# Expert stage of its own: steps of 512 gate and up columns, one buffer for each weight, a pass's results turned in the next pass

## The chip, the cores and the metric

The kernel runs on one NeuronCore of a Trainium2 chip. The metric is the device time of one launch in microseconds. Matrix products run on TensorE (PE in the profile, PEld for its weight loads), elementwise work on VectorE (DVE) and ScalarE (ACT), gathers and scatters are issued by GpSimd (POOL), and most loads by SyncE (SP). Each engine works through its own instructions in program order. Engines wait for one another on semaphores.

## What is computed

A backbone of two layers over 1024 latent tokens of 1024 numbers. The first layer is attention with a gated mixer and a dense SwiGLU; the second is a pooling mixer and a mixture of experts. The change touches the experts alone:

```python
def _moe_swiglu(h, w_router, w_gate, w_up, w_down):
    tok = h.reshape(-1, D)
    logits = (tok @ w_router).astype(jnp.float32)
    top_val, top_idx = lax.top_k(logits, TOP_K)          # 2 of 8 experts
    weights = jax.nn.softmax(top_val, axis=-1)
    ...
    g = lax.ragged_dot(xs, w_gate, group_sizes)          # 1024 -> 3584
    u = lax.ragged_dot(xs, w_up, group_sizes)            # 1024 -> 3584
    y = lax.ragged_dot(jax.nn.silu(g) * u, w_down, group_sizes)   # 3584 -> 1024
    y = y * weights.reshape(-1)[order][:, None].astype(y.dtype)
    out = jax.ops.segment_sum(y, token_of, num_segments=n)
```

Inputs are float32. The kernel splits every operand into a rounded part (hi) and the rest (lo) and forms each product from three matmuls: hi by hi, hi by lo, lo by hi.

## The kernel before

**Passes.** A table made on the chip lists the passes of the expert stage: one expert and at most 512 of its tokens each. In this run there are nine. The token count, rounded up to 16, is the pass's width. Every engine holds one code body for each width, and at the end of a pass it loads the next width from the table and branches to that body (`each_width`, L2130 to L2172). The passes of this run have, in order, these widths: few (128 or less), 240, 352, 336, few, 336, 144, 304, 288.

**Three kinds of pass.** In a wide pass (over 256 tokens) weights are stationary, tokens move, and each block of 128 hidden columns takes 8 row blocks times three matmuls. In a narrow pass (144 to 256 tokens) the tokens' hi and lo parts stand side by side in one moving operand, so the product with the hi weights is one matmul (L2367) and that with lo another (L2368). VectorE then has to add the two halves out of PSUM (`add_gate`, `add_up`, L2782) before the silu. In a pass of few tokens the roles change: tokens are stationary and 256 weight columns move (L2483 to L2485); the down product moves 512 columns (L2518 to L2520).

**Chunks.** `expert_mlp_phase` (L1972) goes through the 3584 hidden columns of an expert in 14 chunks of 256, that is two blocks f = 0 and 1. All weights of a chunk have two buffers in SBUF, taken in turn. Per chunk SP loads 1 MB each of gate, up and down (L2202, L2204, L2210). ScalarE rounds each of them into hi (L2580), and VectorE subtracts to get lo, in place of the raw weights (L2770). PE's order in a chunk is gate 0, up 0, gate 1, up 1, and then the down product of the chunk before.

**PSUM.** Two banks hold gate results (one for each f), two hold up results, four hold down results. A gate bank may be written again when the silu of its last use is done (`pe.wait_ge(freed, ...)`); a narrow silu reads what `add_gate` has added.

**Elementwise chain of a block.** After gate: (narrow: `add_gate` on DVE) and silu on ACT (L2605). After up: (narrow: `add_up` on DVE), the product `whole` on DVE (L2806), rounding on ACT (`round_hidden`, L2614), the rest on DVE (`rest_hidden`, L2813). In a wide pass DVE also adds each down product to an accumulator (L2832); a narrow pass accumulates in PSUM.

**End of a pass.** The last down product has the transposes of the next pass's tokens between its blocks (L2356); ACT and DVE make the hi and lo tokens from them (L2626, L2629, L2838). Then PE transposes the pass's results (`turn_result`, L2462), only as many tiles of 128 tokens as the pass has, and ACT and DVE weigh them into `y_out` (L2726, L2981). Then each engine branches to the next body. A pass of few tokens has its results with tokens on partitions already and transposes none. GpSimd scatters the tiles with an indirect DMA (L3215). After the last pass an output phase normalizes the last rows and stores them.

**Loops.** Twelve of a pass's chunks run in a hardware loop whose body is two chunks, six turns.

Of the kernel before, what the change touches and what calls it, by code (L numbers as in the profile page):

```python
# [10 lines left out]
P = 128  # L11
D = 1024
# [16 lines left out]
FF_EXPERT = 3584  # L29
# [14 lines left out]
KD = D // P  # L44
TX = SEQ // P
TC = CTX_LEN // P
CHUNK_FF = 256
FB = CHUNK_FF // P
TOKENS = 512
TILES_PASS = TOKENS // P  # L50
# [8 lines left out]
WIDTHS = tuple(range(P, TOKENS + 1, ROUND))  # L59


MAX_PASSES = N_EXPERTS + (TOP_K * SEQ - N_EXPERTS) // TOKENS
# [39 lines left out]
def phase_semaphores(nc, ctx, phase):  # L102

    used = []

    def clear():
        nc.clear_and_free_semaphores(used)
        nc.all_engine_barrier(sem_only=True)

    def sem(name):  # L110
        used.append(nc.alloc_semaphore(f"{phase}_{name}"))
        return used[-1]

    ctx.callback(clear)
    return sem
# [2879 lines left out]
            each_width(dve, "dve", one_pass)  # L2995


def backbone(nc, a, tables, out):
    F, R, I = mybir.dt.float32, mybir.dt.float32r, mybir.dt.int32
    dram = dict(tables)  # L3000
# [4 lines left out]
    with outer:  # L3005
        outer.enter_context(nc.allow_non_contiguous_dma(reason="small vectors and tables, one number to a partition"))

        def sb(stack, n, s, d=F):
            return stack.enter_context(nc.sbuf_tensor(n, s, d))

        keep = {
            "ident": sb(outer, "ident", [P, P]),

            "ffn_cols": sb(outer, "ffn_cols", [P, 3, KD]),
            "moe_cols": sb(outer, "moe_cols", [P, 3, KD]),
            "weight": sb(outer, "weight", [P, TOP_K, TX]),
            "token_of": sb(outer, "token_of", [P, LISTED_TILES], I),
            "weight_of": sb(outer, "weight_of", [P, LISTED_TILES]),
            "row_now": sb(outer, "row_now", [P, TILES_PASS], I),
# [14 lines left out]
        with left:  # L3034
            keep["attn_cols"] = left.enter_context(nc.sbuf_tensor("attn_cols", [P, 4, KD], F))
            keep["c_silu"] = left.enter_context(nc.sbuf_tensor("c_silu", [P, 2, KD], F))
            with right:
                with tokens_side:
# [16 lines left out]
                    for name, shape, dtype in (("q_parts", [P, Q_HEADS, SEQ], R), ("k_parts", [P, 4, SEQ + CTX_LEN], R),  # L3055
# [14 lines left out]
                                                                offset=keep["ffn_x_at"] + KD * 2 * TOKENS * 4)  # L3070
                keep["ffn_first_lo"] = nc.alloc_sbuf_tensor_at("ffn_first_lo", [P, KD, 2, CHUNK_FF], R,
                                                               offset=keep["ffn_x_at"] + KD * 2 * TOKENS * 4)
# [4 lines left out]
                with nc.sbuf_tensor("mod_sum", [P, len(REST_VECTORS) - PROJ_VECTORS, D], F) as keep["mod_sum"]:  # L3077
                    keep["w_out_raw_at"] = nc.sbuf_base
                    keep["w_out_raw"] = nc.alloc_sbuf_tensor_at("w_out_raw", [P, KD, D], F, offset=nc.sbuf_base)
                    at = keep["gm_bias_at"] = nc.sbuf_base + 2 * KD * D * 4  # L3080
# [17 lines left out]
        with pooling:  # L3098
# [11 lines left out]
            for name, shape in (("pool_band", [P, groups, 3, P]),   # L3110
# [10 lines left out]
                             y_out=keep["dense_rows"], x_rows=keep["x_first"], early=keep, pooled=keep, x2=dram["x2"], pool_mod=dram["pool_mod"])  # L3121
# [19 lines left out]
        class results:  # L3141
# [3 lines left out]
            @staticmethod  # L3145
            def name_rows(pool, p):
                here = bass.ds(p * TILES_PASS, TILES_PASS)
                pool.tensor_copy(keep["row_now"][:, :], keep["token_of"][:, here]).then_inc(named, 1)
                pool.wait_ge(named, p + 1)
                return pool.tensor_copy(keep["weight_now"][:, :], keep["weight_of"][:, here])  # L3150
# [62 lines left out]
            @staticmethod  # L3213
            def add(pool, t, rows):
                return pool.indirect_dma_start(dram["x3"][0:SEQ, :], bass.IndirectOffsetOnAxis(ap=keep["row_now"][:, t:t + 1], axis=0),  # L3215
                                               rows, None, bounds_check=SEQ - 1, oob_is_err=False, compute_op=mybir.AluOpType.add)
# [8 lines left out]
        keep["out_ld"] = [outer.enter_context(nc.semaphore(f"out_ld{i}")) for i in range(2)]  # L3225
        keep["out_st"] = [outer.enter_context(nc.semaphore(f"out_st{i}")) for i in range(2)]
        keep["gain_ld"], keep["out_chain"] = (outer.enter_context(nc.semaphore(n)) for n in ("gain_ld", "out_chain"))
        expert_mlp_phase(nc, "moe", (MAX_PASSES, FF_EXPERT // CHUNK_FF), experts, keep["moe_cols"], keep["ident"], slot_tile,
                         None, keep["table"], None, dram["pool_mod"][3, :], results, keep["moe_y"], x_rows=keep["moe_rows"])
        output_phase(nc, keep, out)  # L3230


# [25 lines left out]
```

## Time and profile before

| | |
|---|---|
| median of 3 runs | 3756.8 us (3750.95 to 3758.36) |
| span of the profiled execution | 3744.3 us, first to last instruction |
| PE busy | 3548.8 us (95%) |
| DVE busy | 2239.4 us (60%) |
| ACT busy | 1649.2 us (44%) |
| POOL busy | 427.9 us (11%) |
| DMA | 609.09 MB, mean 163 GB/s |
| expert stage, first gate matmul to last down matmul | 1449.3 to 3716.5 us |

Matmuls are pipelined: the profile's duration of one (314 ns) is longer than the distance to the next. What a run of matmuls costs is therefore read from the length of a stretch and the number of matmuls in it, not from a mean duration. "issue" as the end of an idle time means that the engine waited for nothing that the profile shows.

### The profile page before, as it was taken

The page shows a single profiled execution, that of the slowest core. Times are in us where ns is not written, and L with a number is a line of the kernel's source. Part 1 is how long each engine was busy: PE and PEld are TensorE (multiplying, and loading weights), DVE is VectorE, ACT ScalarE, POOL GpSimd, SP SyncE. Part 2 cuts the span into 40 slices and gives each one's busy share as a digit, 9 for nine tenths or more (in the row PEclk, how much of TensorE's full clock was granted, in tenths as well). Part 3 has the DMA queues.
Part 4 walks back from the last instruction along what each step waited for, and adds up shares of the span by engine and source line. Part 5 has one row for each costly group of instructions (what it writes and reads, how often), then busy time and mean ns, then how long its engine had stood idle before and what let it go on. Part 6 is the DMA issues. An engine that isn't in the chain of part 4 may idle for free. (4 is left out here: it accounts for less than half of the span.)

```text
span 3744.3 us, 60019 instructions
## 1 busy us (share of the span) xinstructions
PE 3548.8 (95%) x22342; PEld 3255.8 (87%) x22343; DVE 2239.4 (60%) x2845; ACT 1649.2 (44%) x1932; POOL 427.9 (11%) x365
## 2 busy tenths in 40 slices
PE   6999999999999876999999999999999999999997
PEld 4996578888888765899999999988999999999997
DVE  3558744445445556876555555567555676665776
ACT  5227543223232255755533343356443565444444
POOL 0007400000000001010100010000100100000673
PEclk7999999999999987999999999999999999999998
DMA  6604335433433126965544444469444575553764
GB/s 221 232 18 167 129 107 169 137 100 91 145 101 101 75 98 215 332 205 197 165 151 134 135 141 146 134 212 344 144 149 134 183 249 177 179 167 119 247 213 141
DMA packets 409785, 609.09 MB, mean 163 GB/s; under 512 B 23571, under 2 KB 337555, under 8 KB 409608
## 3 DMA queue, kind: packets, MB, share of 16 engines
q1 hardware_dynamic: 386152, 542.02, 42.9%
q0 software_dynamic: 23168, 63.86, 5.5%
q8 instruction: 87, 1.43, 0.2%
q10 hardware_dynamic: 288, 1.05, 0.1%
q14 instruction: 90, 0.74, 0.1%
HBM read 586.80 MB, written 41.98 MB: 168 GB/s over the span
## 5 line engine op out<-in xcount | busy, mean ns | idle before, releaser
L2770 DVE TENSOR_TENSOR moe_gu_lo<-moe_raw_gu_lo,moe_gu_hi 128x2048 fp32r<-128x2048 f32 x254 | 588.3, 2316 | 100.5 <-ACT moe_gu_hi L2580 100.4
L2580 ACT ACTIVATE moe_gu_hi<-moe_raw_gu_lo 128x2048 fp32r<-128x2048 f32 x254 | 485.8, 1913 | 279.4 <-DMA moe_raw_gu_lo<-in_moe_w_gate 214.5
L2369 PE MATMUL moe_g<-moe_x,moe_gu_hi 128*128 128x336 f32 (+3 forms) x1120 | 351.1, 314 | 22.2 <-issue 17.3
L2370 PE MATMUL moe_g<-moe_x,moe_gu_hi 128*128 128x336 f32 (+3 forms) x1120 | 350.4, 313 | 1.4 <-issue 1.4
L2371 PE MATMUL moe_g<-moe_x,moe_gu_lo 128*128 128x336 f32 (+3 forms) x1120 | 350.7, 313 | 0.0
L2369 PE MATMUL moe_y<-moe_h,moe_d_hi 128*128 128x336 f32 (+3 forms) x1120 | 348.1, 311 | 0.4 <-DVE moe_y_t L2832 0.3
L2371 PE MATMUL moe_u<-moe_x,moe_gu_lo 128*128 128x336 f32 (+3 forms) x1120 | 346.9, 310 | 0.0
L2371 PE MATMUL moe_y<-moe_h,moe_d_lo 128*128 128x336 f32 (+3 forms) x1120 | 346.9, 310 | 0.0
L2369 PE MATMUL moe_u<-moe_x,moe_gu_hi 128*128 128x336 f32 (+3 forms) x1120 | 346.2, 309 | 0.0
L2370 PE MATMUL moe_u<-moe_x,moe_gu_hi 128*128 128x336 f32 (+3 forms) x1120 | 346.0, 309 | 0.0
L2370 PE MATMUL moe_y<-moe_h,moe_d_hi 128*128 128x336 f32 (+3 forms) x1120 | 346.0, 309 | 0.0
L2832 DVE SCALAR_TENSOR_TENSOR moe_y_t<-moe_y,moe_cols,moe_y_t 128x336 f32<-128x336 f32 (+3 forms) x520 | 275.4, 550 | 91.2 <-PE moe_y L2371 90.3
L2806 DVE TENSOR_TENSOR moe_h_full<-moe_h_full,moe_u 128x336 f32<-128x336 f32 (+3 forms) x140 | 68.6, 490 | 436.8 <-PE moe_u L2371 432.5
L2770 DVE TENSOR_TENSOR moe_d_lo<-moe_raw_d_lo,moe_d_hi 128x2048 fp32r<-128x2048 f32 x126 | 289.7, 2299 | 47.4 <-ACT moe_d_hi L2580 47.4
L2614 ACT ACTIVATE moe_h<-moe_h_full 128x336 fp32r<-128x336 f32 (+5 forms) x196 | 86.6, 442 | 470.2 <-DVE moe_h_full L2806 466.4
L3215 POOL DMA_INDIRECT scratch_x<-moe_y,row_now x32 | 62.9, 1967 | 1880.6 <-PE moe_u L2371 911.0
L2580 ACT ACTIVATE moe_d_hi<-moe_raw_d_lo 128x2048 fp32r<-128x2048 f32 x126 | 239.9, 1904 | 10.9 <-DMA moe_raw_d_lo<-in_moe_w_down 10.9
L2369 PEld LDWEIGHTS moe_g<-moe_x,moe_gu_hi 128*128 128x128 f32 x1120 | 213.8, 191 | 23.5 <-issue 23.5
L2370 PEld LDWEIGHTS moe_g<-moe_x,moe_gu_hi 128*128 128x128 f32 x1120 | 214.0, 191 | 2.2 <-issue 2.2
L2371 PEld LDWEIGHTS moe_g<-moe_x,moe_gu_lo 128*128 128x128 f32 x1120 | 214.0, 191 | 0.0
L2369 PEld LDWEIGHTS moe_y<-moe_h,moe_d_hi 128*128 128x128 f32 x1120 | 210.2, 188 | 1.1 <-DVE moe_y_t L2832 0.7
L2371 PEld LDWEIGHTS moe_u<-moe_x,moe_gu_lo 128*128 128x128 f32 x1120 | 210.4, 188 | 0.0
(513 smaller groups left out, 9132.0 us busy)
## 6 DMA issues: line engine op xcount, KB each, us to landing
moe_raw_gu_lo<-in_moe_w_gate SPq DMA_DIRECT2D x127, 1024.0 KB
moe_raw_gu_lo<-in_moe_w_up SPq DMA_DIRECT2D x127, 1024.0 KB
moe_raw_d_lo<-in_moe_w_down SPq DMA_DIRECT2D x126, 1024.0 KB, 5.5
ffn_raw_d_lo<-in_ffn_w_down SPq DMA_DIRECT2D x22, 1024.0 KB, 4.9
proj_w_mod<-in_w_ada POOLq DMA_DIRECT2D x10, 2048.0 KB, 9.6
att_w_mod<-in_w_ada SPq DMA_DIRECT2D x10, 2048.0 KB, 7.7
ffn_first_raw<-in_ffn_w_gate SPq DMA_DIRECT2D x11, 1024.0 KB, 5.4
ffn_first_raw<-in_ffn_w_up SPq DMA_DIRECT2D x11, 1024.0 KB, 7.9
```

Source lines behind the costliest of these rows:

```text
L2369: pe.matmul(bank[:, 0:width], wh, moving[:, 0, 0:width], start=start, stop=False)
L2370: pe.matmul(bank[:, 0:width], wh, moving[:, 1, 0:width], start=False, stop=False)
L2371: return pe.matmul(bank[:, 0:width], wl, moving[:, 0, 0:width], start=False, stop=stop)
L2580: act.activation(hi[par][:, :, :], raw[par][:, :, :], ACT.Copy).then_inc(rounded, 1)
L2614: act.activation(h[par][:, f, 0, 0:width], h_full[:, f, 0:width], ACT.Copy).then_inc(h_rounded, 1)
L2770: dve.tensor_tensor(lo[par][:, :, :], raw[par][:, :, :], hi[par][:, :, :].bitcast(F), ALU.subtract).then_inc(split, 1)
L2806: dve.tensor_tensor(h_full[:, f, 0:width], h_full[:, f, 0:width], up, ALU.mult)\
L2832: dve.scalar_tensor_tensor(y_t[:, db, 0:cols], y_ps[db % 4][:, 0:cols], gate, y_t[:, db, 0:cols], ALU.mult, ALU.add).then_inc(y_added, 1)
L3215: return pool.indirect_dma_start(dram["x3"][0:SEQ, :], bass.IndirectOffsetOnAxis(ap=keep["row_now"][:, t:t + 1], axis=0), rows, None, boun ...
```

## The change

The expert stage gets a function of its own, `expert_phase`; the dense SwiGLU keeps the old one.

- A step takes 512 hidden columns (four blocks, f = 0 to 3), so a pass has 7 steps instead of 14 chunks.
- Gate, up and down each have one buffer of 2 MB (hi and lo) instead of two of 1 MB. Loads, rounding and subtraction go in halves of 1 MB. The first half is loaded again when PE has signalled its last use (`g_first`, `u_first`, `d_first`), the second when the product is done. DRAM rows of gate and up are 2 KB long instead of 1 KB.
- PE's order in a step is gate 0 to 3, the down product of the step before, up 0 to 3. Gate and up still have two PSUM banks each, block f takes bank f % 2.
- The elementwise buffers `h_full` are two, by f % 2; `h` is one buffer of four blocks.
- All four tiles of a pass's results are transposed and weighed in the first step of the next pass, and after the last pass behind the loop. The first pass does so with zeros.
- In a pass of few tokens gate and up move 512 columns; at its end the results are copied to `y_out` and transposed (`flip_few`), so that the next pass can treat them like any other.
- A pass's scatter is issued in the next pass, behind the weighing.

```diff
+        g_hi, u_hi = (sb(f"{n}_hi", [P, KD, CHUNK_EX], R) for n in "gu")
+            def gate(p, c, width, narrow):                                         # PE
+                for f in range(FQ):
+                    pe.wait_ge(silu_done, n * FQ + f - 1 + BANKS)
+                    for k in range(KD):
+                        if f == 0 and k % KH == 0:
+                            pe.wait_ge(g_split, 2 * n + k // KH + 1)
...
+                        last = product(g_ps[f % 2], wh, wl, x[:, k, :, :], width, narrow, k == 0, k == KD - 1)
+            def one_pass(p, width, narrow, load_width):                            # PE
+                gate(p, 0, width, narrow)
+                turn_result(p, (0, 1))
+                up(p, 0, width, narrow, (0, 1))
+                turn_result(p, (2, 3))
+                up(p, 0, width, narrow, (2, 3))
+                def step(c):
+                    gate(p, c, width, narrow)
+                    down(p, c - 1, width, narrow)
+                    up(p, c, width, narrow, range(FQ))
...
+                load_width(p + 1)
+                down(p, C - 1, width, narrow, True)
...
+            def pass_of_few(p, load_width):                                        # PE
+                def step(c):
+                    gate_few(p, c, 0)
+                    turn_few(p, c - 1)
+                    gate_few(p, c, 1)
+                    down_few(p, c - 1)
+                    up_few(p, c, 0)
+                    up_few(p, c, 1)
...
+                with act.Fori(0, C - 1) as i:                                      # ACT
+                    c, n = i + 1, p * C + i + 1
+                    silu(p, c, 0, width, narrow)
+                    round_u(n, 0)
+                    silu(p, c, 1, width, narrow)
+                    round_u(n, 1)
+                    for j in range(2):
+                        round_g(n + 1, j)
+                    round_hidden(p, c, 0, width)
+                    silu(p, c, 2, width, narrow)
+                    round_hidden(p, c, 1, width)
+                    silu(p, c, 3, width, narrow)
+                    round_d(n, 0)
+                    round_hidden(p, c, 2, width)
+                    round_d(n, 1)
+                    round_hidden(p, c, 3, width)
...
+            def add_gate(p, c, f, width):                                          # DVE
+                dve.wait_ge(g_done, n * FQ + f + 1)
+                dve.wait_ge(h_split, n * FQ + f - 1 + BANKS)
+            def hidden(p, c, f, width, narrow):
+                if narrow:
+                    add_up(p, c, f, width)
+                whole(p, c, f, width, narrow)
+                rest_hidden(p, c, f, width)
+                if narrow and f < FQ - 2:
+                    add_gate(p, c, f + 2, width)
+                def step(c, first=False):
+                    if narrow:
+                        add_gate(p, c, 0, width)
+                    rest_u(n, 0)
+                    if narrow:
+                        add_gate(p, c, 1, width)
+                    rest_u(n, 1)
...
+                    rest_g(n + 1, 0)
+                    rest_g(n + 1, 1)
+                    hidden(p, c, 0, width, narrow)
+                    hidden(p, c, 1, width, narrow)
+                    rest_d(n, 0)
+                    hidden(p, c, 2, width, narrow)
+                    rest_d(n, 1)
+                    hidden(p, c, 3, width, narrow)
...
+                with dve.Fori(0, C - 1) as i:                                      # DVE, few
+                    whole_few(p, i)
+                    rest_d(p * C + i, 1)
+                    rest_u(n, 0)
+                    rest_few(p, i)
+                    rest_u(n, 1)
...
-        expert_mlp_phase(nc, "moe", (MAX_PASSES, FF_EXPERT // CHUNK_FF), experts, keep["moe_cols"], ...)
+        expert_phase(nc, experts, keep["moe_cols"], keep["ident"], keep["table"], slot_tile, results, ...)
```

## Rows read from the trace of the kernel before

**Rows 1.** Page, part 1: busy time, share of span and instructions of each engine.
```profile
PE 3548.8 (95%) x22342; PEld 3255.8 (87%) x22343; DVE 2239.4 (60%) x2845; ACT 1649.2 (44%) x1932; POOL 427.9 (11%) x365
```
**Rows 2.** Stretches of six passes: length, busy PE, PEld, DVE, ACT, POOL, clock, DMA, GB/s.
```profile
1449.20:1591.60 142.40, 131.29 (x901) 121.02 (x901) 109.81 (x78) 101.05 (x88) 0.83 (x1) 0.97 0.93 316
1591.60:1819.80 228.20, 228.20 (x1600) 214.46 (x1601) 157.13 (x168) 123.56 (x123) 12.72 (x11) 0.99 0.60 201
2480.00:2631.80 151.80, 132.38 (x903) 120.46 (x901) 111.02 (x80) 101.58 (x89) 15.82 (x11) 0.97 0.92 312
2950.30:3145.80 195.50, 192.52 (x1600) 191.78 (x1601) 139.38 (x168) 119.37 (x124) 17.22 (x11) 0.98 0.72 239
3152.00:3435.00 283.00, 282.95 (x2048) 282.89 (x2049) 174.61 (x215) 126.53 (x125) 13.96 (x11) 0.99 0.51 162
3442.20:3716.50 274.30, 272.75 (x2048) 271.55 (x2049) 192.95 (x215) 125.58 (x124) 159.28 (x159) 0.99 0.61 206
```
**Rows 3.** PE alone: blocks 240 gate, 240 down, 144 gate, 336 gate, few gate-up, down.
```profile
1657.27:1659.88 2.61, 2.61 (x18) 1.00 0.00 0
1662.49:1667.88 5.39, 5.39 (x51) 1.00 0.76 237
3003.90:3005.88 1.98, 1.98 (x19) 1.00 1.10 353
...
2201.33:2205.01 3.68, 3.68 (x27) 1.00 1.02 338
...
1533.16:1538.99 5.83, 5.83 (x51) 1.00 1.09 367
1538.99:1541.74 2.75, 2.75 (x14) 1.00 0.98 337
```
**Rows 4.** Timeline of DVE in the pass of 240: start us, us, operation [idle before].
```profile
1663.18 0.65 DVE L2782 TENSOR_REDUCE moe_h_full<-moe_u 128x240 f32<-128x480 f32 x1
1664.02 0.41 DVE L2806 TENSOR_TENSOR moe_h_full<-moe_h_full 128x240 f32<-128x240 f32 x1 [0.19 <-DVE moe_h_full L2782]
1664.90 0.41 DVE L2813 TENSOR_TENSOR moe_h<-moe_h_full,moe_h 128x240 fp32r<-128x240 f32 x1 [0.47 <-ACT moe_h L2614]
1666.71 2.29 DVE L2770 TENSOR_TENSOR moe_d_lo<-moe_raw_d_lo,moe_d_hi 128x2048 fp32r<-128x2048 f32 x1 [1.39 <-ACT moe_d_hi L2580]
1670.70 0.66 DVE L2782 TENSOR_REDUCE moe_h_full<-moe_g 128x240 f32<-128x480 f32 x1 [1.70 <-PE moe_g L2368]
```
**Rows 5.** Timeline of ACT in the same stretch.
```profile
1664.78 1.90 ACT L2580 ACTIVATE moe_d_hi<-moe_raw_d_lo 128x2048 fp32r<-128x2048 f32 x1
...
1671.39 0.41 ACT L2605 ACTIVATE moe_h_full<-moe_h_full 128x240 f32<-128x240 f32 x1 [1.50 <-DVE moe_h_full L2782]
...
1682.53 1.28 ACT L2580 ACT_TABLE_LOAD   x1
```
**Rows 6.** DVE groups, shapes apart, 1600 to 3744 us: xcount | busy us, mean ns | idle.
```profile
L2806 DVE TENSOR_TENSOR moe_h_full<-moe_h_full,moe_u 128x336 f32<-128x336 f32 x56 | 28.2, 504 | 201.2 <-PE moe_u L2371 196.9 <-issue 4.2
L2813 DVE TENSOR_TENSOR moe_h<-moe_h_full,moe_h 128x288 fp32r<-128x288 f32 x28 | 25.4, 906 | 0.5 <-ACT moe_h L2614 0.5
L2782 DVE TENSOR_REDUCE moe_h_full<-moe_g 128x144 f32<-128x288 f32 x28 | 12.8, 457 | 19.1 <-PE moe_g L2368 19.0
```
**Rows 7.** ACT groups, 1600 to 3744 us: loads of the silu's table.
```profile
L2605 ACT ACT_TABLE_LOAD x42 | 53.9, 1283 | 0.8
```
**Rows 8.** Page, part 5: first gate matmuls of the wide passes' products and their idle time.
```profile
L2369 PE MATMUL moe_g<-moe_x,moe_gu_hi 128*128 128x336 f32 (+3 forms) x1120 | 351.1, 314 | 22.2 <-issue 17.3 <-DVE moe_x L2838 4.8
```
**Rows 9.** Timeline of PE from the pass of 240 to that of 352.
```profile
1820.95 1.09 PE L2462 MATMUL moe_y<-ident,moe_y_t 128*128 128x128 f32 x8
1826.85 0.66 PE L2369 MATMUL moe_g<-moe_x,moe_gu_hi 128*128 128x352 f32 x1 [4.81 <-issue]
```
**Rows 10.** DMA issues by line: count, KB each, median us to landing.
```profile
moe_raw_d_lo<-in_moe_w_down SPq DMA_DIRECT2D x126, 1024.0 KB, 5.5
...
proj_w_mod<-in_w_ada POOLq DMA_DIRECT2D x10, 2048.0 KB, 9.6
```

More of the change, by code:

```diff
@@ L47 @@
 CHUNK_FF = 256
+CHUNK_EX = 512
 FB = CHUNK_FF // P
@@ L3227, in backbone @@
         keep["gain_ld"], keep["out_chain"] = (outer.enter_context(nc.semaphore(n)) for n in ("gain_ld", "out_chain"))
-        expert_mlp_phase(nc, "moe", (MAX_PASSES, FF_EXPERT // CHUNK_FF), experts, keep["moe_cols"], keep["ident"], slot_tile,
-                         None, keep["table"], None, dram["pool_mod"][3, :], results, keep["moe_y"], x_rows=keep["moe_rows"])
+        expert_phase(nc, experts, keep["moe_cols"], keep["ident"], keep["table"], slot_tile, results, keep["moe_rows"], keep["moe_y"])
         output_phase(nc, keep, out)
```

664 lines of the change are left out of this document (added).

## The prediction

> **What bounds the kernel now.** I read the page first, for which engine is full, then the table by stretch, one stretch a pass, then the timeline inside one pass. PE is busy 95% of the span [rows 1]. In the expert stage the reader should compare a stretch's length with PE's busy time: the passes of 240, 144, 304 and 288 tokens leave PE at most 3 us idle each, and only the two passes of few tokens leave 11 and 19 us, with DMA at 0.93 and 0.92 [rows 2]. So PE bounds every wide and narrow pass, DVE and ACT have a third to a half of their time free, and weights arrive in time. A change in buffers or in loads has nothing to win there. What it can win is at the passes' ends: in five of them PE stood 22.2 us before the first gate matmul, 17.3 of them put down to issue [rows 8]; one such gap, of 4.81 us, follows the last transposes [rows 9].
>
> **The change, part by part.** S is the moment when PE starts up block 0 of a step; all durations are from the rows named.
>
> *Narrow passes, the main term.* Today each chunk has two blocks and two gate banks, so a bank is written again a whole chunk later. The new step has four gate blocks on two banks: gate block 2 waits for the silu of block 0 of its own step, and that silu waits for `add_gate(0)`, which stands on DVE behind everything of the step before, the last thing being `hidden(3)`. I follow that queue for 240. A gate or up block takes 2.61 us, the down product 2 x 5.39 = 10.8 [rows 3]; PE alone would need 8 x 2.61 + 10.8 = 31.7 a step. Up block 1 ends at S+5.2, and DVE can start about 0.2 later: the down product began at 1662.49 [rows 3] and ran 5.39 to 1667.88, the next gate block 2.61 to 1670.49, and the add of it starts at 1670.70 [rows 4]. `hidden(1)` runs from the add to the end of the rest, 1663.18 to 1665.31 = 2.1 [rows 4]: S+7.5. `add_gate(3)` 0.6 and silu(3) 0.4 [rows 4, 5]: S+8.6; only then is ACT free for the first half of down, 1.9, and DVE subtracts, 2.29: S+12.8. `hidden(2)` up to the rounding 1.7, second half of down 1.9 + 2.3, `hidden(3)` 2.1: S+20.8. Then `add_gate(0)` 0.6 and silu(0) 0.4: S+21.8. Gate block 2 was due after four up and two gate blocks, S+15.7: PE stands 6.2 us. Block 3 waits for silu(1), whose add is behind `rest_u(0)` on DVE and so behind the rounding of up on ACT: 1.9 + 2.3 + 0.6 + 0.4 = 5.2 after silu(0), where block 2 took 2.6: another 2.6. A step loses 8.8, six steps 53, and the first step about 4 (its block 3 waits in the same way, and up block 2 waits for `hidden(0)`, which is behind both halves of gate): 57 us.
>
> For 144 a gate block is 1.98 [rows 3], the add 0.457 [rows 6], the other small operations about 0.3; the four halves' operations of 1.9 and 2.3 are the same. Silu(0) is ready at S+18.7 and due at S+11.9: 6.8, then 3.0 for block 3; six steps 59, the first 6: 65 us. Sum of the narrow passes **+122**. Lower bound 88 (6.5 a step and 10 for both first steps, if one rounding of down and one hand-over fall into a time in which DVE is waiting anyway), upper bound 130 (0.7 a step more, for hand-overs and the loop's own branch).
>
> *The clock.* PEclk is 0.97 to 0.99 in these stretches [rows 2]. A stand of 6 us may cost a stretch at the lower level of 1.2 GHz; the block behind it then takes up to 2.6 us longer, but block 2 is followed by 2.6 us of waiting that swallow this. Bounds 0 and 12 x 2.6 = 31; I take **+6**, near the lower end for that reason.
>
> *Wide passes.* The same queue without the adds. For 336 (block 3.68 [rows 3], small operations 0.5 [rows 6]): up 1 ends S+7.4, `hidden(1)` and silu(3) to S+9.6, down's first half S+13.8, `hidden(2)` to the rounding S+14.8, second half S+18.9, `hidden(3)` to the rounding S+19.9, a table load 1.28 [rows 5], silu(0) S+21.6. Due 6 x 3.68 = S+22.1: no stand. 352 has more room. At 304 a block is 283 / 2048 x 24 = 3.31 [rows 2]: ready S+20.8, due S+19.9, 0.9 a step. At 288 it is 3.2: ready S+20.3 or, with the slow subtractions of that pass (0.906 instead of about 0.45 [rows 6]), S+21; due S+19: about 2. Sum 5 + 12 = **+17**, bounds 0 (no table load in the chain) and 35. The table load is in it because the rows show 42 loads of silu's table, six for each of seven passes [rows 7], as often as the loop of two chunks turns. The Trainium skill (ScalarE activation tables: per-element evaluation and per-set limits, Table sets in the compiler and the runtime) says that table loads are placed per block of code, and the trace's count agrees. By that rule the new loop body, which begins with silu(0), has one load just ahead of it; without the rule the term would be about 4 instead of 17.
>
> *Passes of few tokens.* A matmul of 256 columns costs 5.83 / 48 = 0.12, one of 512 2.75 / 12 = 0.23 [rows 3], so gate and up gain little: PE's floor for a step is 48 x 0.23 + 24 x 0.23 + 0.4 = 17.0 against 18.1 for two chunks. With one buffer a half of up is freed 2.75 before the step begins, lands 5.5 later [rows 10], is rounded (1.9) and subtracted (2.3): 7.0 into the step. On DVE this `rest_u` is ahead of `rest_few` (0.7), on which the down product waits: 7.7, due at 5.9. So 18.8 a step. The first step needs 5.5 + 5.5 of products, 32 transposes of 3.5 and 1 of waits (15.5); the second waits about 7 for gate and for `whole_few`, which DVE reaches behind four evictions and three subtractions (24.5); the end has the down product, copies, the flip and the branch (19). Pass: 15.5 + 24.5 + 5 x 18.8 + 19 = 153, against 142.4 and 151.8 [rows 2]: **+12** for both; bounds -15 and +50.
>
> *Transposes.* They leave the pass's end and come into the next pass's first step, after the gate blocks, still on PE. All four tiles are turned: 32 in each of seven wide and narrow passes and 32 behind the loop, 256 against 19 tiles x 8 = 152 now. 104 more at 1.09 / 8 = 0.14 [rows 9]: **+14**. The gap of 4.8 at the branch stays, since PE still branches at the end of a pass; only what stands before it goes. At the very end the branch now comes ahead of the last transposes: **+5**.
>
> Loads, gathers and scatters: SP's order (gate, down, up) follows PE's, and in a wide or narrow step each half has two thirds of the step to come back, 21 us at 240, against 5.5 + 1.9 + 2.3: hidden. Scatters wait for the next pass's weighing, some 10 us later than now, on POOL, which is busy 159 of 274 us in the last pass [rows 2]: nothing.
>
> Sum: 122 + 6 + 17 + 12 + 14 + 5 = 176. The profiled execution's span is 3744.3, the median of the runs 3756.8, 12.5 lie around the span: 3744.3 + 176 + 12.5 = **3933 us**.
>
> **The rivals.**
> *A, the forecast*: narrow passes stand at gate block 2. Against it: DVE is busy only 157 of 228 us [rows 2]; but it is order, not load, that makes it late.
> *B, weights come late.* With one buffer the passes of few tokens wait for their loads: if a half lands in 9.6 us, as 2 MB do [rows 10], instead of 5.5, each of 12 steps grows by 4.1: 49 on top, 3982. For it DMA at 0.92 [rows 2], against it larger rows and only one half in flight at most times. The Trainium skill (Trainium Kernel Development and Optimization, Best Practices) tells to double-buffer so that transfers lie beside compute, and so speaks against one buffer; the two-thirds of a step left for each half are why I give it little.
> *C, the narrow chain is shorter than I read it*, and PE does not stand there: 3933 - 128 = 3805.
> *D, faster: PE stays the bound everywhere.* Passes of few tokens run at PE's floor of 17.0 and without the waits in the second step (5 x 1.8 + 7 less for each: 153 - 16 = 137, so -20 for both), the next pass's gate follows the last down product at once (-22 [rows 8]), and only 14 + 5 of the rest is paid: -23, 3734. The gaps put down to issue speak against it. It decides only if DVE reaches `add_gate(0)` within 1.9 us of due (12 narrow steps x 1.9 = 23).
>
> **How the numbers follow.** 0.2% of this kernel is about what a measurement can tell from no change. Chances: A 0.70, with its bounds 3849 (88 + 0 + 0 - 15 + 14 + 5) to 4022 (130 + 31 + 35 + 50 + 14 + 5 on top of 3757); B 0.10; C 0.12; D 0.08. The likeliest gives 3933; a range of 3835 to 4030 holds A and B and leaves most of C and D out. Faster by over 0.2%: 0.05, within 0.2%: 0.02 (both of D), slower 0.93.
>
> **What would show it.** In the changed kernel's trace the gate group of the narrow passes should carry idle time of some 100 us, ended by ACT's silu or DVE's add, in gaps of 5 to 7 and 2 to 3 us; narrow steps should be near 40 and 36 us long; the pass of 336 should keep its 314 us and the first gate matmul of a pass its gap of about 4.8. I am wrong if narrow stretches stay near 228 and 195, or if passes of few tokens leave 140 to 170.

## The result, and the profile after

The changed kernel takes 4029.7 us, the kernel before 3757.0 (medians of four runs each): a ratio of 1.074, 95% interval 1.0727 to 1.0754. The sign and the main wait were as forecast; the size was not: +273 us, where +176 stood in the sum. That is the very end of the stated range (4030), and above A's own bound of 4022. The profiled execution's span is 4021.8, against 3744.3 before.

The page, parts 1 and 2 (busy time, share, instructions; the clock granted in 40 slices). Against [rows 1] PE is busy longer but for a smaller share, with fewer matmuls: so there is standing, and time at a lower clock. The two sixes of the clock row stand for 3117 to 3318 us, in the pass of 144.

```profile
PE 3664.7 (91%) x21854; PEld 3331.8 (83%) x21855; DVE 2132.1 (53%) x2572; ACT 1563.3 (39%) x1851; POOL 445.9 (11%) x366
...
PEclk8999999999999979998999999999998668999998
```

The table by stretch, columns as in [rows 2]; each stretch runs from a pass's first gate matmul to the next pass's (few tokens, 240, few, 144, 304; the last, of 288, to its own last transposes).

```profile
1451.14:1607.09 155.95, 134.11 (x605) 107.51 (x605) 114.78 (x77) 103.05 (x79) 10.96 (x7) 0.96 0.80 289
1607.09:1914.21 307.12, 251.84 (x1633) 232.57 (x1633) 164.32 (x174) 114.85 (x120) 12.97 (x11) 0.90 0.43 150
2580.00:2746.30 166.30, 137.20 (x606) 109.34 (x605) 115.17 (x78) 99.90 (x77) 19.98 (x11) 0.93 0.79 282
3077.20:3399.70 322.50, 259.07 (x1632) 255.99 (x1632) 147.23 (x174) 109.54 (x119) 16.58 (x11) 0.73 0.42 145
3399.70:3698.50 298.80, 288.76 (x2080) 288.06 (x2080) 155.82 (x166) 116.26 (x120) 15.66 (x11) 0.99 0.45 154
3698.50:3990.80 292.30, 278.64 (x2081) 277.01 (x2081) 165.51 (x166) 113.81 (x118) 162.76 (x159) 0.98 0.60 204
```

Measured in the same way (first gate to first gate), the pass of 240 grew by 71.8 us, that of 144 by 120.9, the five wide passes by 51.7 together, the two of few tokens by 28.2; start and end have 5 more. That is about 277.5, the difference of the spans. The column to read first is PE's: in the two narrow passes it is idle 55 and 63 us, where [rows 2] show 0 and 3 (their stretches end with the last product); and 144 was granted 0.73 of the clock, where it had 0.98.

What PE waited for in the expert stage (waiting tile and line, releaser, us in total, times, longest):

```profile
PE moe_g L3267 <- ACT moe_h_full L3505: 83.8, 22, 7.0
PE moe_g L3247 <- DVE moe_h_full L3688: 42.7, 7, 9.3
PE moe_y L3398 <- DVE moe_h L3745: 24.2, 12, 4.5
PE moe_g L3269 <- issue: 17.3, 5, 4.4
...
PE moe_u L3267 <- DVE moe_h_full L3688: 8.9, 2, 4.7
...
PE moe_g L3269 <- ACT moe_h_full L3505: 1.2, 1, 1.2
```

Line by line: the narrow gate blocks that wait for a silu (forecast); `turn_rows`, which waits at a pass's end for the last hidden block (not forecast); the down product of the passes of few tokens (forecast in kind); the gap put down to issue, 17.3 as in [rows 8] (forecast to stay); the second half of the first step's up product in narrow passes (forecast); and the wide gate, 1.2 us in all, where 17 stood in the sum. Left out above are, among smaller ones, the narrow passes' gap put down to issue (7.7) and the first step's up product in wide passes (7.5, not forecast).

The forecast chain, in a step of the pass of 240. DVE's timeline, then ACT's. The up product of the step before began at 1711.39, which is the prediction's S.

```profile
1722.14 2.29 DVE L3660 TENSOR_TENSOR moe_d_lo<-moe_raw_d_lo,moe_d_hi 128x2048 fp32r<-128x2048 f32 x1 [2.27 <-ACT moe_d_hi L3492]
...
1727.80 2.29 DVE L3660 TENSOR_TENSOR moe_d_lo<-moe_raw_d_lo,moe_d_hi 128x2048 fp32r<-128x2048 f32 x1 [1.39 <-ACT moe_d_hi L3492]
...
1731.66 0.41 DVE L3693 TENSOR_TENSOR moe_h<-moe_h_full,moe_h 128x240 fp32r<-128x240 f32 x1 [0.47 <-ACT moe_h L3512]
1732.23 0.66 DVE L3668 TENSOR_REDUCE moe_h_full<-moe_g 128x240 f32<-128x480 f32 x1 [0.16 <-DVE moe_h L3693]
```
```profile
1732.92 0.40 ACT L3505 ACTIVATE moe_h_full<-moe_h_full 128x240 f32<-128x240 f32 x1 [1.29 <-DVE moe_h_full L3668]
...
1738.05 0.40 ACT L3505 ACTIVATE moe_h_full<-moe_h_full 128x240 f32<-128x240 f32 x1 [2.93 <-DVE moe_h_full L3668]
```

`hidden(3)` ends at S+20.7 (forecast S+20.8), silu(0) at S+21.9 (S+21.8), and silu(1) 5.1 behind it (5.2). The step is 40.6 us long (40.5).

The pass of 144, table by stretch. A clock of 0.50 is the low one of its two levels, 1.2 GHz, 1.00 the high one, 2.4 GHz. Then two down products of this pass:

```profile
3113.50:3151.00 37.50, 34.38 (x156) 34.16 (x157) 12.22 (x13) 8.88 (x9) 10.60 (x8) 0.50 0.48 161
3151.00:3161.30 10.30, 8.59 (x70) 8.42 (x69) 4.81 (x8) 4.70 (x6) 0.00 (x0) 1.00 0.56 194
3161.30:3174.90 13.60, 7.54 (x32) 7.32 (x33) 8.25 (x8) 4.61 (x6) 0.00 (x0) 0.50 0.07 18
3174.90:3202.20 27.30, 22.77 (x194) 22.59 (x193) 13.87 (x17) 9.05 (x9) 0.00 (x0) 1.00 0.64 229
3202.20:3239.80 37.60, 34.22 (x155) 33.99 (x156) 12.21 (x13) 8.72 (x9) 0.00 (x0) 0.50 0.31 108
```
```profile
3213.19:3233.67 20.48, 20.48 (x99) 20.48 (x97) 4.96 (x3) 3.82 (x2) 0.00 (x0) 0.50 0.27 100
3263.75:3274.46 10.71, 10.71 (x98) 10.71 (x97) 4.45 (x3) 3.83 (x2) 0.00 (x0) 1.00 0.53 193
```

There is a low stretch in each step of the loop, of some 37.5 and 13.6 us by turns. Each begins while PE stands at the gate. A long one goes on through a down product in which PE is never idle: it takes 20.48 us instead of 10.72, and the up blocks behind it 10.7 instead of 7.88. A short one ends with the gate. In the loop of the pass of 240 the low stretches are at most 6.8 us long and end within gate block 2; of the 2.6 us that block 3 was to wait, at most 0.6 is left, so the slow block costs nothing more. All down products of the loop take 10.76.

The end of the pass of 240 in PE's timeline: the wait of `turn_rows`, then the first gate matmul of the next pass.

```profile
1893.97 1.09 PE L3247 MATMUL moe_g<-ident,moe_rows 128*128 128x128 f32 x4 [9.32 <-DVE moe_h_full L3688]
...
1914.21 0.42 PE L3269 MATMUL moe_g<-moe_x,moe_g_hi 128*128 128x352 f32 x1 [3.65 <-issue]
```

### The profile page after: what moved, and what is told of

Same layout as the page of the kernel before. It is cut to its first block and busy times, and to the rows that moved or that the text cites. A ratio compares the mean times of both kernels' runs of the same rounds, so it can differ in the third digit from the quotient of the medians.

```text
span 4021.8 us, 56888 instructions
## 1 busy us (share of the span) xinstructions
PE 3664.7 (91%) x21854; PEld 3331.8 (83%) x21855; DVE 2132.1 (53%) x2572; ACT 1563.3 (39%) x1851; POOL 445.9 (11%) x366
## 5 line engine op out<-in xcount | busy, mean ns | idle before, releaser
L3482 ACT ACTIVATE moe_g_hi<-moe_raw_g_lo 128x2048 fp32r<-128x2048 f32 x128 | 245.0, 1916 | 426.3 <-DMA moe_raw_g_lo<-in_moe_w_gate 426.3
L3655 DVE TENSOR_TENSOR moe_u_lo<-moe_raw_u_lo,moe_u_hi 128x2048 fp32r<-128x2048 f32 x126 | 289.9, 2309 | 185.0 <-ACT moe_u_hi L3487 179.3
L3650 DVE TENSOR_TENSOR moe_g_lo<-moe_raw_g_lo,moe_g_hi 128x2048 fp32r<-128x2048 f32 x128 | 294.5, 2302 | 174.6 <-ACT moe_g_hi L3482 174.5
L3269 PE MATMUL moe_g<-moe_x,moe_g_hi 128*128 128x336 f32 (+3 forms) x1120 | 350.5, 313 | 18.5 <-issue 17.3
L3269 PE MATMUL moe_u<-moe_x,moe_u_hi 128*128 128x336 f32 (+3 forms) x1120 | 348.7, 311 | 7.5 <-DVE moe_h_full L3688 7.5
L3271 PE MATMUL moe_g<-moe_x,moe_g_lo 128*128 128x336 f32 (+3 forms) x1120 | 348.6, 311 | 0.0
L3270 PE MATMUL moe_g<-moe_x,moe_g_hi 128*128 128x336 f32 (+3 forms) x1120 | 348.6, 311 | 0.0
L3270 PE MATMUL moe_u<-moe_x,moe_u_hi 128*128 128x336 f32 (+3 forms) x1120 | 346.9, 310 | 0.0
L3271 PE MATMUL moe_u<-moe_x,moe_u_lo 128*128 128x336 f32 (+3 forms) x1120 | 346.9, 310 | 0.0
L3267 PE MATMUL moe_g<-moe_x,moe_g_hi 128*128 128x480 f32 (+1 forms) x448 | 169.1, 438 | 91.6 <-ACT moe_h_full L3505 83.8
L3487 ACT ACTIVATE moe_u_hi<-moe_raw_u_lo 128x2048 fp32r<-128x2048 f32 x126 | 240.3, 1907 | 16.0 <-DMA moe_raw_u_lo<-in_moe_w_up 16.0
L3269 PEld LDWEIGHTS moe_g<-moe_x,moe_g_hi 128*128 128x128 f32 x1120 | 212.5, 190 | 20.1 <-issue 18.4
L3269 PEld LDWEIGHTS moe_u<-moe_x,moe_u_hi 128*128 128x128 f32 x1120 | 211.1, 188 | 8.7 <-DVE moe_h_full L3688 8.7
```

The costliest lines, as they stand in the source:

```text
L3267: pe.matmul(out, wh, moving[:, :, 0:width], start=start, stop=False)
L3269: pe.matmul(bank[:, 0:width], wh, moving[:, 0, 0:width], start=start, stop=False)
L3270: pe.matmul(bank[:, 0:width], wh, moving[:, 1, 0:width], start=False, stop=False)
L3271: return pe.matmul(bank[:, 0:width], wl, moving[:, 0, 0:width], start=False, stop=stop)
L3482: act.activation(g_hi[:, rows, :], raw_g[:, rows, :], ACT.Copy).then_inc(g_rounded, 1)
L3487: act.activation(u_hi[:, rows, :], raw_u[:, rows, :], ACT.Copy).then_inc(u_rounded, 1)
```

## The experiments

A ratio below is a kernel's time to that of the kernel before on the same chip, with its 95% interval. The changed kernel's own is 1.074.

**1. DVE's order in the narrow passes.** The two subtractions of the down weights go behind the next step's gate adds (those of the last step behind the loop), and `add_gate(1)` goes ahead of `rest_u(0)`. So both waits of the forecast are touched, that of block 2 and that of block 3:

```diff
 def step(c, first=False):
     if narrow:
         add_gate(p, c, 0, width)
+        rest_d(n - 1, 0)
+        add_gate(p, c, 1, width)
+        rest_d(n - 1, 1)
     rest_u(n, 0)
-    if narrow:
-        add_gate(p, c, 1, width)
     rest_u(n, 1)
     ...
     hidden(p, c, 1, width, narrow)
-    rest_d(n, 0)                      # wide passes keep it
     hidden(p, c, 2, width, narrow)
-    rest_d(n, 1)                      # wide passes keep it
     hidden(p, c, 3, width, narrow)
```

> Changed kernel, but in the narrow passes DVE's two subtractions of a step's down weights stand behind the next step's add_gate(0) and add_gate(1), no longer among the hidden blocks; nothing else is moved. Theory 1 (gate block 2 waits for DVE's order alone): silu(0) comes some 2 us before gate block 2 is due, steps of 240 fall from 40.6 to 31.7 us and those of 144 from a mean of 44.4 to 26.5, since with the stand the low clock goes too; 240 pass about 250, 144 pass about 210, time 3850 to 3880. Theory 2 (DVE or the weights have too little time in a step, whatever the order): steps stay above 36 and 33, time above 3950. Theory 3 (the clock of the 144 pass falls without the stand as well): 240 at 31.7, but steps of 144 with a mean above 31, time 3900 to 3930.

Measured: 3879.8 us, ratio 1.0353 [1.0335, 1.0371], some 145 us less. One step of 240 and one of 144, from gate to gate:

```profile
1681.24:1712.91 31.67, 31.67 (x226) 29.85 (x225) 21.58 (x23) 14.20 (x15) 0.00 (x0) 1.00 0.56 200
3143.30:3171.02 27.72, 26.93 (x226) 26.59 (x226) 19.12 (x23) 13.61 (x14) 0.00 (x0) 1.00 0.65 227
```
```profile
PE moe_g L3247 <- DVE moe_h_full L3688: 28.3, 7, 5.3
...
PE moe_g L3267 <- ACT moe_h_full L3505: 10.1, 15, 1.8
```

The wait for the silu falls from 83.8 to 10.1, and PE is never idle in a step of 240. With the same loads, buffers and instructions only the order changed, so theory 2 is out. The 144 pass falls to 234.1, not to 210: its steps are 27.7 instead of 26.5, and one low stretch of 27.3 us is left, which brings their mean to 30.5. Theory 1 holds but for that one stretch; theory 3 would have had one in most steps.

**2 and 3. Is it the stand that lowers the clock in the pass of 144?** PE fills its wait by computing gate blocks 0 and 1 again; all but the last result of each is overwritten.

```diff
+again = 2 if width == 144 and f < 2 and c > 0 else 0      # experiment 3: 4
-for k in range(KD):
+for k in [*range(KD)] * (again + 1):
```

> Changed kernel, but in steps 1 to 7 of the 144 pass PE computes gate blocks 0 and 1 three times each (the first two results are overwritten): 4 blocks of 1.98 us, 7.9 us, put into a stand of 11.6 us. Theory 1 (the low clock of this pass comes from PE's standing): the down and up blocks keep 10.7 and 7.9 us in each step, steps are 37 to 38 us without the alternation, the 144 pass falls from 322.6 to about 270, time 3975 to 3985, though PE does more. Theory 2 (the low clock has another cause, such as the narrow products): the alternation stays, time 4025 to 4060. Theory 3 (no clock at all, PE's blocks are slow for want of data): the pass grows by up to 55, time to 4085.

> Changed kernel, but in steps 1 to 7 of the 144 pass PE computes gate blocks 0 and 1 five times each: 8 blocks of 1.98 us, 15.8 us, more than the stand of 11.6 us, so PE doesn't stand in these steps at all. Theory 1 (a stand is what lowers the clock in this pass): all seven down products keep 10.7 us, steps are 42.4 us (26.5 + 15.8), the 144 pass takes 305 to 315, time 4010 to 4022. Theory 2 (the products of 144 columns lower it whether PE stands or not): several down products still take 20.5, pass above 330, time 4035 to 4080.

Measured: with two repeats 4021.7 us (1.0707 [1.0672, 1.0743]), with four 4022.2 (1.0715 [1.0696, 1.0733]). A gate and the down product behind it, with two repeats:

```profile
3178.80:3198.43 19.63, 17.67 (x130) 17.50 (x129) 11.59 (x12) 7.43 (x8) 0.00 (x0) 0.90 0.33 110
3198.43:3218.91 20.48, 20.48 (x98) 20.48 (x97) 4.96 (x3) 3.82 (x2) 0.00 (x0) 0.50 0.28 99
```
```profile
3194.74 0.61 PE L3267 MATMUL moe_g<-moe_x,moe_g_hi 128*128 128x288 f32 x1 [1.96 <-ACT moe_h_full L3508]
```

With four, one gate and then all steps of the pass in one stretch:

```profile
3117.24:3140.92 23.68, 23.68 (x203) 23.68 (x202) 8.90 (x6) 8.08 (x6) 6.79 (x8) 1.00 0.43 142
...
3106.10:3365.50 259.40, 254.79 (x2120) 254.62 (x2119) 120.85 (x136) 83.62 (x87) 8.35 (x9) 1.00 0.45 159
```

(The pass has seven steps, so six follow the first, and not seven as was written.) Two repeats did not do it: a stand of 2 us was left in five of the six steps, and three of the six down products in the loop still took 20.48, as many as in the changed kernel. Taken alone this looked like theory 2. With four there is no stand; the clock is full for 259 us, every down product takes 10.72, and the pass is 8 us shorter although PE computes 15.8 us more in each of six steps. So the products of 144 columns do not lower the clock by themselves; the low stretches come with the stands between them. But a stand does not settle what follows it. Of the five stands of 2 us with two repeats, three were followed by low stretches of 27 to 31 us and two by 3.4 us, after which the down product took its 10.72:

```profile
3277.46:3296.85 19.39, 17.38 (x131) 17.21 (x129) 11.48 (x12) 7.33 (x8) 0.00 (x0) 0.91 0.33 110
3296.85:3307.57 10.72, 10.72 (x99) 10.72 (x97) 4.07 (x3) 3.83 (x2) 0.00 (x0) 1.00 0.56 191
```

Experiment 1 has its one long stretch behind a stand of 1.5 us. Experiments 4 and 5 leave this pass's code as it is, and 4 and 5 of its six down products take 20.48, where the changed kernel has 3. What decides between a long and a short stretch was not found.

**4. The end of a wide pass.** In wide steps the two subtractions of the down weights go behind `hidden(3)`:

```diff
 hidden(p, c, 1, width, narrow)
-rest_d(n, 0)
 hidden(p, c, 2, width, narrow)
-rest_d(n, 1)
 hidden(p, c, 3, width, narrow)
+rest_d(n, 0)
+rest_d(n, 1)                          # narrow as before
```

> Changed kernel, but in the wide passes DVE's two subtractions of a step's down weights stand behind hidden(3), no longer ahead of hidden(2) and hidden(3); narrow passes untouched. Theory 1 (behind a pass's last up block PE waits for the tail of the hidden blocks before it may turn the next tokens): the stands of 4.6 to 5.5 us at the end of the five wide passes shrink to 1 to 2 each, and nothing else moves: 4.0 x 5 = 15 to 20 us, time 4010 to 4015. Theory 2 (PE stands there for the token rows or for the branch): unchanged, 4025 to 4035.

Measured: 4025.6 us, 1.073 [1.0699, 1.0762]: no gain that can be measured. Waits of the expert stage, and PE's timeline at the end of the pass of 352:

```profile
PE moe_g L3247 <- DVE moe_h_full L3688: 22.1, 7, 9.3
...
PE moe_y L3269 <- DVE moe_d_lo L3660: 9.6, 10, 2.8
```
```profile
2234.48 0.63 PE L3247 MATMUL moe_g<-ident,moe_rows 128*128 128x128 f32 x4 [0.80 <-DVE moe_h_full L3688]
2237.68 0.42 PE L3269 MATMUL moe_y<-moe_h,moe_d_hi 128*128 128x352 f32 x1 [0.60 <-DVE moe_d_lo L3660]
2239.88 0.43 PE L3269 MATMUL moe_y<-moe_h,moe_d_hi 128*128 128x352 f32 x1 [0.97 <-DVE moe_d_lo L3660]
```

The stand shrank as theory 1 said (42.7 to 22.1 in all; what is left is mostly the narrow passes'), so its cause is right. But half of it came back as a new wait of the down product for the very subtractions that were put off. In the profiled execution the five wide passes are 13 us shorter together; the pass of 144, with more of its long low stretches (336.7 us instead of 322.5), hides that.

**5. The passes of few tokens.** ACT rounds and DVE subtracts the hidden values ahead of the up weights:

```diff
-round_u(n, 0)
 round_few(p, i)
+round_u(n, 0)
 ...
-rest_u(n, 0)
 rest_few(p, i)
+rest_u(n, 0)
```

> Changed kernel, but in the two passes of few tokens ACT rounds and DVE subtracts the hidden values ahead of the first half of the up weights, no longer behind it. Theory 1 (the down product waits for this order: 4.5 us before the down product, 12 times): down starts 1.8 to 2.7 us earlier, steps fall from 18.7 to 16.0 to 17.0, both passes together shorter by 20 to 32 us, time 3998 to 4010. Theory 2 (weights bound these passes, by loads or by DVE's subtractions, 15.1 us a step): the up product becomes late by as much, time 4022 to 4038.

Measured: 4007.6 us, 1.0687 [1.0644, 1.0731], some 20 less; the interval meets that of the changed kernel, so the passes themselves decide. They take 146.1 and 148.6 us where they took 155.9 and 166.3, 27.5 less together. In the same execution the pass of 144 took 344.0, 21.5 more, which hides most of it:

```profile
1448.80:1594.90 146.10, 133.03 (x605) 108.50 (x605) 114.20 (x77) 102.47 (x79) 12.16 (x7) 0.96 0.84 309
2569.60:2718.20 148.60, 130.09 (x606) 105.38 (x604) 114.95 (x78) 99.41 (x77) 21.99 (x11) 0.98 0.88 315
```

Most steps of the first of them take 16.8 us, which is PE's own work, and the wait of 24.2 us in the down product is 0.6. One buffer for each weight brings them in time; theory 2 is out.

**6. Three orders together.** Experiments 1 and 5, and in wide steps both subtractions ahead of `hidden(2)`, with ACT's rounding made early enough for it:

```diff
 silu(p, c, 2, width, narrow)
+round_d(n, 0)
 round_hidden(p, c, 1, width)
 silu(p, c, 3, width, narrow)
-round_d(n, 0)
+round_d(n, 1)
 round_hidden(p, c, 2, width)
-round_d(n, 1)
 round_hidden(p, c, 3, width)
```

> Changed kernel with three changes of order and nothing else: narrow passes as in the run that moved DVE's subtractions of the down weights behind the next step's gate adds; passes of few tokens as in the run that put the hidden values ahead of the up weights; and in wide steps ACT rounds the first half of the down weights ahead of round_hidden(1) and the second ahead of round_hidden(2), so that DVE subtracts both ahead of hidden(2). Theory 1 (three separate waits): the gains add up, 150 and 24, and at the end of each of five wide passes the stand shrinks by 2.5 to 3 us without the down product waiting for its weights, 13: time 3835 to 3850. Theory 2 (the ends of the wide passes give the gain back in the token chain): 3848 to 3860. Rival of both (a part of the loss is one buffer for each weight, which no order can mend): above 3870.

Measured: 3816.7 us, 1.0173 [1.0157, 1.0189]: 213 of the 273 us are gone, more than expected. Some of PE's waits:

```profile
PE moe_u L3267 <- DVE moe_h_full L3691: 10.5, 2, 5.5
PE moe_g L3247 <- DVE moe_h_full L3691: 10.4, 7, 2.1
PE moe_u L3269 <- DVE moe_h_full L3691: 6.9, 4, 2.2
```

The wait of `turn_rows` for the hidden block (L3247) is 10.4 us in all (42.7), without the down product's new wait of experiment 4. Between the profiled executions, of 4021.8 and 3816.3 us, the gains add up pass by pass: the narrow passes are 145.6 us shorter (146.6 in experiment 1), those of few tokens 27.4 (27.5 in experiment 5), the five wide ones 27, start and end 5. The wide ones are where more came than the 13 of theory 1.

**7. Turning back at the pass's own end.** Experiment 6 with `turn_result` and the evictions behind a pass's last down product:

```diff
 gate(p, 0, width, narrow)
-turn_result(p, (0, 1))
 up(p, 0, width, narrow, (0, 1))
-turn_result(p, (2, 3))
 up(p, 0, width, narrow, (2, 3))
 ...
 down(p, C - 1, width, narrow, True)
+turn_result(p + 1, range(TILES_PASS))   # evictions too
```

> The kernel of the three orders (run of this call), but a pass's results are turned at the pass's own end, behind its last down product (four tiles, 32 transposes, as many as in the changed kernel), no longer in the next pass's first step; steps of 512 columns and one buffer for each weight stay. Theory 1 (turning in the next pass hides the waits of the end): the end of each pass grows by 3.5 us of transposes and 2 to 4 of waits for the last add and for the evictions, the first step loses only the 3.5: this kernel is 20 to 40 us slower than the three orders. Theory 2 (the first step pays as much in waits of its own, 2.6 to 6 us in which up block 2 stands behind the second half of the turning): within 15 us of the three orders, either way.

Measured: 3910.1 us, 1.0409 [1.0388, 1.0429], 93 us slower than experiment 6. The boundary from 352 to 336: turning and what follows to the first gate, the first gate, the first up product.

```profile
2204.19:2213.44 9.25, 3.71 (x33) 3.48 (x33) 3.01 (x4) 2.75 (x4) 1.61 (x1) 0.97 0.40 63
2213.44:2229.58 16.14, 16.14 (x97) 16.14 (x97) 4.59 (x2) 5.79 (x5) 3.67 (x2) 0.91 0.44 63
2229.58:2251.65 22.07, 17.38 (x98) 17.10 (x97) 11.34 (x9) 9.20 (x8) 10.28 (x8) 0.85 0.55 194
```

Theory 1 has the sign but a third of the size. Of the 9.25, the transposes have 3.7 and a gap put down to issue 5.5; in experiment 6 the gap at this boundary is 2.5. And the up product, 14.72 of work, takes 22.07: DVE reaches `hidden(0)` only behind two splits of gate weights, and the turning no longer fills that wait. Over all passes, three waits of PE:

```profile
PE moe_g L3269 <- issue: 31.9, 5, 9.8
PE moe_u L3269 <- DVE moe_h_full L3685: 30.2, 5, 8.1
PE moe_u L3267 <- DVE moe_h_full L3685: 17.5, 2, 9.8
```

The last two are the first step's up product: 47.7 where experiment 6 has 17.4, 30 of the 93. The gaps put down to issue at the first gate of wide and narrow passes are 41.4 instead of 24.7, another 17, and why they grew was not tested. The turning's own waits are some 18 instead of 4. The rest was not split; the mean granted clock fell from 0.969 to 0.958.

**8 and 9. The order of the first step.** On experiment 6, `hidden(0)` and `hidden(1)` go ahead of the next step's gate splits; in 9 the narrow passes' rounding of the down weights also goes behind `round_hidden(3)`.

```diff
 evict(p, 1)
-for j in range(2):
-    rest_g(p * C + 1, j)
 hidden(p, 0, 0, width, narrow)
 hidden(p, 0, 1, width, narrow)
+for j in range(2):
+    rest_g(p * C + 1, j)               # ACT's round_g likewise
```

> The kernel of the three orders, with one more: in the first step of a narrow or wide pass ACT and DVE do hidden(0) and hidden(1) (and the silus between) right behind the first two evictions and split the next step's gate weights after that, not before. Theory 1 (the second half of the turning is followed by a stand because hidden(0), which frees the bank of up block 2, is queued behind two splits of gate weights): the stretch from the second half of the turning to up block 2 shrinks to about 1.7 to 2.5 us (6.9 and about 6.5 in the narrow passes, 2.5 to 4.5 in the wide ones), 20 to 35 us in all with the low clock of the first down product of 144, time 3780 to 3797. Theory 2 (the stand is the evictions' own): unchanged, 3810 to 3825. Theory 3 (the gate weights of the second step become late instead): the first stretch shrinks and the second step's gate grows by as much, 3805 to 3830.

> As the run of this call with the first step's new order, and in the first step of the two narrow passes ACT rounds the down weights behind round_hidden(3), no longer ahead of round_hidden(2), which they held up by 3.7 us. Theory 1 (this is what delays the second step's gate block 2 in the narrow passes, 1.6 to 3.9 us over the 9.1 and 10.5 of the later steps): 3 to 6 us less than that run, and the first down product of 144 keeps the high clock. Theory 2 (down's weights then come late by as much): the same time within 5 us.

Measured: 3803.2 us (1.0139 [1.0120, 1.0158]) and 3817.6 (1.0188 [1.0174, 1.0202]). In the first of them the stretch from the second half of the turning to up block 2 is 1.66 to 1.75 us in every pass (1.68 to 7.4 in experiment 6), so theory 1 names the cause of that stand. But the second step's gate grew: 15.6 instead of 14.72 in 336, 16.9 instead of 13.2 in 304, 14.1 instead of 12.0 in 240. Mostly it is theory 3, with a gain of 13 us that is hardly more than the intervals leave open. The last move lost 14 instead, by the medians. In 240 that gate is 18.9, 4.8 more, and neither theory had that; the rest of the 14 isn't found in the profiled executions, whose spans are 3816.7 and 3814.0.

No order tried beats the kernel before. Of what is left at 1.0139, most lies in the two narrow passes (247 and 231 us against 235 and 202). The split of that rest into causes was not tested.

## Why the prediction was wrong, step by step

- **Narrow chain: right.** The queue behind `add_gate(0)` was met within 0.2 us at each point in 240, and experiment 1 removes it by order alone. Rivals C (no stand) and D (faster) fell with it.
- **Clock: a step that failed, +6 where 47 were measured.** I took +6 with an upper bound of 31, since the block behind a stand is followed by waiting that swallows its slowness. That holds in 240 and not in 144. There three of the six down products in the loop cost 9.8 more each (29 us), the up products behind them 2.8 (8), and the gate blocks mostly 19.5 instead of the 17.6 in my step of 36.2 (9 in all): 47 us. After a first of 48, the steps alternate between 38 and 51. The bound priced one slow block for each stand; the clock stayed low through the whole of the following product. It was drawn too tight. Even 47 is one draw: the same pass's code took 14 and 21 us more in experiments 4 and 5.
- **A wait that I did not see, at nothing in the sum: 42.7 us at the ends of seven passes.** I wrote that the gap at the branch stays and looked no further there. `turn_rows` takes the banks of gate and up and so needs the last hidden block, which in the new step has both subtractions of the down weights, 4.6 us, ahead of it. It was the same queue that I had followed for the gate; I followed it to the next step only, and not out of the last one. Of 4.4 to 9.3 us a pass, experiment 6 takes back most.
- **The sum.** The forecast was 97 us short. Clock +41, ends of passes +43, few tokens +16, the up product of wide first steps +7.5, the table load below -16: these make some 91. The range's upper end held the result only because bounds of other terms were wide; neither of the two steps above was in it at its size.
- **Wide passes: right total for 336 and 352 inside the loop, wrong for 304 and 288.** The term of 17 rested on a table load in each turn of the loop. Lines of ACT from 1600 us on show one a pass:

```profile
L3505 ACT ACT_TABLE_LOAD x7 | 9.0, 1283 | 25.4 <-issue 25.4
```

  Against 42 in [rows 7]. Without the load the chain is in time, and steps of 304 take 3 x 13.23 us, PE's own work. The Trainium skill (ScalarE activation tables: per-element evaluation and per-set limits, Table sets in the compiler and the runtime) has loads placed per block of code; that the new loop body would be one with a load of its own was my step, and this trace does not bear it out. The wide passes nevertheless grew by 52: 24 are the wait of `turn_rows`, 7.5 that of the first steps' up products, 3.7 the gap ahead of the very last transposes; the rest was not split.
- **Few tokens: mechanism right, size off.** 18.65 a step was measured where I had 18.8, with the down product waiting for `rest_few` behind `rest_u`. I had 12 for both passes; it was 28. In the second pass the second to fourth steps took more, with down products of 7.1 to 7.9 instead of 5.6 and second gate halves of up to 7.4, the wait for `rest_few` included. Rival B was wrong: with the order mended, single buffers keep PE busy (experiment 5).
- **The end and the transposes.** The +5 for the end was too little: from the last down product to the end of the span it is 34.7 us instead of 27.7, and 3.7 of these 7.0 are the gap ahead of the last transposes. Turning in the next pass was costed at 14 for more transposes, with no gain. Against turning the same four tiles at the pass's end it saves 93 (experiment 7): in part because it fills a wait of the first step that it did not cause, in part by shorter gaps at the boundary, whose cause stays open. Against the kernel before there is little of it: there the first gate matmuls of the wide passes waited 22.2 us [rows 8], here 18.5.

## What to carry to other kernels

When a change makes a step reuse a PSUM bank within itself, follow the queue of the engine that frees it, to the next user of that bank in the loop and also to whoever takes it when the loop ends. Work that stands ahead of the freeing operation (here 4.6 us of weight splits a step) can cost far more than itself, and an order may win most of it back before any buffer is added: 213 of 273 us here, by three orders. Price the clock as a stretch, not as one block, wherever stands return in each step of short products.

## What the runs showed of the hardware

A low stretch of TensorE's clock did not end when PE was busy again. In the pass of 144 it lasted up to 37.5 us, of which PE was busy 34, with a down product of 20.48 us without an idle moment inside it; the next one began some 10 us after its end, in the next step. In the pass of 240, where PE stood some 6 us a step against 8, it lasted at most 6.8 in the loop. Without a stand the same products ran 259 us at the full clock. Stands of 2 us, in gates with PE busy 16.4 to 17.7 of 18.3 to 19.7 us, were followed by 27 to 31 us at 1.2 GHz three times and by 3.4 us twice, and which of the two follows is not shown.
